# Two products' leading tiles taken in step behind a norm, in a two-model transformer kernel

**Profiler page.** The page is one execution under the profiler, slowest core; times in us unless marked ns, Lnnn a source line. Parts: engine busy times, 40 slices in busy tenths (PEclk is TensorE's granted clock), DMA queues, the critical chain, the costliest instruction groups (busy, mean ns, idle before and its releaser), DMA issues. The chain is left out here.

```text
span 3239.2 us, 59844 instructions
## 1 busy us (share of the span) xinstructions
PE 3021.6 (93%) x25438; PEld 2402.3 (74%) x25438; DVE 1839.7 (57%) x2665; ACT 1393.1 (43%) x2369; POOL 668.7 (21%) x542
## 2 busy tenths in 40 slices
PE   8979999999979999999999999889688888799999
PEld 6757788887756788887668888667477777588887
DVE  6665533445666543446675737474466767457464
ACT  6455322235465422234464424345465655344242
POOL 1000311212000311212001101133275746011010
PEclk9989999999989999999999999989899999899999
DMA  4101333232101333232012323325310111133232
GB/s 149 52 8 61 103 98 96 93 96 80 59 12 58 99 98 95 94 97 75 7 53 92 113 82 102 106 94 199 134 46 30 49 36 42 45 94 111 81 98 82
DMA packets 82344, 260.72 MB, mean 80 GB/s; under 512 B 9632, under 2 KB 13216, under 8 KB 81824
## 3 DMA queue, kind: packets, MB, share of 16 engines
q1 hardware_dynamic: 71424, 235.39, 22.9%
q10 hardware_dynamic: 10656, 21.50, 1.8%
HBM read 235.89 MB, written 20.97 MB: 79 GB/s over the span
## 5 line engine op out<-in xcount | busy, mean ns | idle before, releaser
L1728 DVE TENSOR_TENSOR mlp_w_lo<-mlp_ring,mlp_w_hi 128x1024 fp32r<-128x1024 f32 (+1 forms) x211 | 251.6, 1193 | 569.2 <-ACT mlp_w_hi L1705 569.1
L1705 ACT ACTIVATE mlp_w_hi<-mlp_ring 128x1024 fp32r<-128x1024 f32 (+1 forms) x211 | 213.3, 1011 | 638.7 <-PE ps L1663 638.7
L1728 DVE TENSOR_TENSOR ffn_w_lo<-ffn_ring,ffn_w_hi 128x1024 fp32r<-128x1024 f32 (+3 forms) x172 | 224.1, 1303 | 433.2 <-ACT ffn_w_hi L1705 433.2
L1705 ACT ACTIVATE ffn_w_hi<-ffn_ring 128x1024 fp32r<-128x1024 f32 (+3 forms) x172 | 187.3, 1089 | 475.4 <-PE ps L1663 474.9
L1662 PE MATMUL ps<-mlp_more_parts,mlp_w_hi 128*128 128x512 f32 x952 | 372.0, 391 | 0.0
L1661 PE MATMUL ps<-tiles_parts,mlp_w_hi 128*128 128x512 f32 x832 | 329.8, 396 | 1.1 <-issue 1.1
L1661 PE MATMUL ps<-ffn_x_parts,ffn_w_hi 128*128 128x512 f32 x792 | 312.6, 395 | 18.1 <-DVE ffn_x_parts L2446 14.2
L1663 PE MATMUL ps<-tiles_parts,mlp_w_lo 128*128 128x512 f32 x832 | 327.8, 394 | 0.0
L1661 PE MATMUL ps<-mlp_more_parts,mlp_w_hi 128*128 128x512 f32 x760 | 306.2, 403 | 15.2 <-DVE mlp_more_parts L1784 8.4
L1663 PE MATMUL ps<-ffn_x_parts,ffn_w_lo 128*128 128x512 f32 x792 | 310.4, 392 | 0.0
L1662 PE MATMUL ps<-ffn_x_parts,ffn_w_hi 128*128 128x512 f32 x792 | 310.2, 392 | 0.0
(11 more groups left out here) (504 smaller groups left out, 6156.9 us busy)
## 6 DMA issues: line engine op xcount, KB each, us to landing
ffn_ring<-in_w_ffn_up SPq DMA_DIRECT2D x88, 512.0 KB, 3.5
mlp_ring<-in_w_up SPq DMA_DIRECT2D x64, 512.0 KB, 3.6
mlp_ring<-in_w_down SPq DMA_DIRECT2D x64, 512.0 KB, 3.5
rwkv_keep<-ffn_ring ACTq DMA_DIRECT2D x64, 256.0 KB, 2.5
sq<-rwkv_keep SPq DMA_DIRECT2D x64, 256.0 KB, 3.1
ffn_ring<-in_w_ffn_down SPq DMA_DIRECT2D x16, 768.0 KB, 4.1
in_ring<-in_w_in SPq DMA_DIRECT2D x22, 512.0 KB, 3.6
mlp_ring<-in_w_in SPq DMA_DIRECT2D x22, 512.0 KB, 3.5
```

The source lines that it names most:

```text
L1705: nc.scalar.activation(w.w_hi[:, n % SPLIT, 0:width], w.ring[:, ring_place(n), 0:width], ACT.Copy).then_inc(s["w_hi_ready"], 1)
L1728: nc.vector.tensor_tensor(w.w_lo[:, n % SPLIT, 0:width], w.ring[:, ring_place(n), 0:width], w.w_hi[:, n % SPLIT, 0:width].bitcast(F32), AL ...
```

**Old kernel.**

| what | before |
|---|---|
| time, median of 3 runs (lowest to highest) | 3240.27 us (3227.36 to 3241.3) |
| profiled execution: own time, span | 3240.95 us, 3239.2 us |
| TensorE matmul busy | 3021.6 us (93%) |
| VectorE busy | 1839.7 us (57%) |
| ScalarE busy | 1393.1 us (43%) |
| GpSimd busy | 668.7 us (21%) |
| mean granted TensorE clock | 0.973 of full |

**Reference program.**

```python
# first block, twice (l = 0, 1)
y = rms_norm(x, in_norm_g[l]) @ w_in[l] + b_in[l]         # gates and 22 tiles of 128 outputs
...                                                       # three mixers
x = x + concat([m_out, h_out, s_out]) @ w_out[l]
x = x + square(relu(rms_norm(x, mlp_norm_g[l]) @ w_up[l])) @ w_down[l]
gate = sigmoid(rms_norm(x, ple_norm_g[l]) @ w_ple_gate[l])
x = x + gate * rms_norm(p[l] @ w_ple_proj[l], ple_post_norm_g[l])
# second block, layer 0
qkv = rms_norm(x, norm_tok[0]) @ swa_w_qkv[0]             # 12 tiles of 128 outputs
...                                                       # attention, conv FFN, then an RWKV layer and its FFN
```

**Modification.**

`in_step` becomes a number, the count of inputs left for the second round, instead of a flag. The two old users keep 4. The gates' product in front of `w_in` (both layers) and `w_qkv` get 3: TensorE now does inputs 0 to 4 of the first tile, 0 to 4 of the second, 5 to 7 of the first, and 5 to 7 of the second. For `w_in` the first tile is the gates' and the second the first of `w_in`. What follows a tile, the sum of squares among it, stands behind that tile's last input as before.

```diff
 LATE = 4
+GATED_LATE = 3
...
-    def __init__(self, weights, base, tiles, ks, rhs, arrived, parts=1, after_first=None, on_act=None, on_dve=None, on_pool=None, last=0, in_step=False, urgent=False):
+    def __init__(self, weights, base, tiles, ks, rhs, arrived, parts=1, after_first=None, on_act=None, on_dve=None, on_pool=None, last=0, in_step=0, urgent=False):
...
                 lin, t, part = slots[n]
-                early = lin.ks - LATE
+                early = lin.ks - lin.in_step
                 if lin.in_step and t == 0:
                     for first, last in ((0, early), (early, lin.ks)):
                         products(n, first, last)
                         products(n + 1, first, last)
...
-    first = Linear(a["w_gates"], layer, 1, DT, normed.rhs, normed.arrived, 1, {0: normed.sums}, act, dve, last=1)
+    first = Linear(a["w_gates"], layer, 1, DT, normed.rhs, normed.arrived, 1, {0: normed.sums}, act, dve, last=1, in_step=GATED_LATE)
...
-    prep.linear = Linear(a["w_qkv"], 0, QKV_TILES, DT, normed.rhs, normed.arrived, 1, {t: beside(t) for t in range(QKV_TILES)}, on_act, on_dve, last=1)
+    prep.linear = Linear(a["w_qkv"], 0, QKV_TILES, DT, normed.rhs, normed.arrived, 1, {t: beside(t) for t in range(QKV_TILES)}, on_act, on_dve, last=1, in_step=GATED_LATE)
...
-        linears.append(added_to_x(nc, m, a[f"w_ffn_down{n}"], layer * DT, tiles, source, in_step=True))
+        linears.append(added_to_x(nc, m, a[f"w_ffn_down{n}"], layer * DT, tiles, source, in_step=LATE))
...
-                      in_step=which == "r")
+                      in_step=LATE if which == "r" else 0)
```

More of the change, by code:

```diff
@@ L1852, in first_steps, with added_to_x @@
     return steps_of(lambda parts, eng, s, t: parts.act(eng, s, t)), steps_of(lambda parts, eng, s, t: parts.dve(eng, s, t))
-def added_to_x(nc, m, weights, base, ks, source, then=None, parts=1, in_step=False):
+def added_to_x(nc, m, weights, base, ks, source, then=None, parts=1, in_step=0):
     def on_dve(dve, s, lin, t):
```

**Outcome.** New time over old: 1.0018, so close to no change.

The changed kernel is slower. Its median is 3242.39 us against 3237.93 us for the kernel before (20 runs of each), 4.5 us apart; the ratio on record, with its own estimate and interval, is 1.0018 (95%: 1.001 to 1.0027), which is 5.8 us (3.2 to 8.7). The profiled execution took 3247.37 us, with a span of 3245.5 us against 3239.2.

A forecast was written before the change was run, and what follows sets the result against it. The prediction took the kernel as bound by the matrix engine, busy for 93% of its span. Its terms, -2.5 (first gate) - 0.3 (second gate) + 1.2 (start), sum to about -1.6 us: 3238.5 us, range 3226 to 3243.

The forecast's parts named there:

- a gain of 0.3 us behind the second gate: At `w_qkv`: the small product behind the second tile needs the first tile's eviction, the reciprocal comes no earlier; gain 0.3 us.
- The first gate: First layer: about 2 us of the 4.2 us wait go, tiles end earlier, fourth tile's weights stay at 768.2; gain 2.5 us.
- the 4 us by which both tiles were to end earlier: First layer's gate: eight inputs' worth of work precedes the last input, so both tiles end some 4 us earlier.
- The kernel's start: First product: nothing gained, sum of squares 3.3 us later, fourth tile's weights at 36.3, wanted at 35.1; loss 1.2 us.
- The slower way that was named: All three products: the later sum of squares delays every following eviction by its full 3.3 us, nothing gained; about 3250 us.

**Why the prediction was wrong.**

**The level was hit by chance, the direction was not.** Forecast were 1.6 us of gain, 3238.5 us with a range of 3226 to 3243. Measured were 3242.39 us, inside the range, but 5.8 us (3.2 to 8.7) of loss against a kernel before whose median over 20 runs is 3237.93 us. The range was as wide as the scatter of single runs, and it started from a median of three that lay 2.3 us higher.

**The main cause.** Behind the second gate, TensorE finishes both leading tiles of `w_qkv` and then waits 3.5 us in front of the first rotation matmul (a small matmul beside the product), which needs the first tile evicted; the granted clock falls to half at that wait. From the first `w_qkv` matmul to the next stage the changed kernel took 205.7 and 205.9 us in two profiles, 199.4 before. Of these 6.3 us, 1.7 are waiting (2.4 and 3.5 us in place of 4.2), 2.9 are matmuls slowed by the clock behind the second wait, and 1.6 are a further fall of the clock at the sixth tile, whose cause stays open. With the rotation put one tile later in both kernels, the change brought the tenth rotation 3.4 us earlier and not 6.2 us later (1.8 earlier and 4.6 later without the fall at the sixth tile).

**The step that failed: "a gain of 0.3 us behind the second gate".** The prediction saw that the small product behind the second tile needs the first tile's eviction, and took the eviction to come at the old time, so that TensorE's lead would only be lost in waiting. Two things were wrong.

- The eviction came 2.2 us later (20.5 us behind the first `w_qkv` matmul, before 18.3). The prediction put the sum of squares at its old time, but it ended 1.5 us later (15.0 us, before 13.5): five more inputs stand ahead of it, some 3.5 us of matmuls (15 at 0.23 us, an estimate), and only 1.8 us of waiting went. The other 0.7 us was not in the prediction at all. ScalarE splits the next weights ahead of the root, can begin only when the first tile has been used, and then loads a table for 1.28 us; with the first tile finished 2.9 us later, the root had to wait for that.
- A wait was charged with its own length alone. Two waits of 2.4 and 3.5 us replace one of 4.2, which is 1.7 us more; but the clock fell at each, and the third tile with its rotation took 9.2 us and not 6.3. With the second wait filled by matmuls whose results nobody reads, the clock stayed up and the stretch was 2.9 us shorter.

**The first gate: right mechanism, gain too large.** Forecast were 2.5 us: part of the wait goes, and the fourth tile's weights, hanging on the reciprocal, take back some. Measured were 1.1 us (146.89 us for the product, before 148.03), and 146.84 with the gates alone in step. The wait that stayed behind the fifth input was 2.4 us as forecast. The term that was too large is the 4 us by which both tiles were to end earlier: of a wait of 4.2 us, 1.8 go when 2.4 stay. They ended 2.5 us earlier, and the rest of that is the clock, which fell for 3.4 us there and for 6.8 before. The fourth tile's weights, forecast at their old time, came 1.5 us later, and the wait for them cost 1.1 us. (The sum of squares of before, read as ending at 759.4 us, ended at 760.3; 759.4 is the start of the next tile's matmuls.) The same code without the change took 147.43 us in one more profile, so part of the 1.1 us is how long the clock happened to stay down.

**The kernel's start: right.** Forecast were 1.2 us of loss, measured 1.4 (147.33 us for the product, before 145.95): the second tile's weights come no earlier than the late inputs, and the later sum of squares makes TensorE wait for the fourth tile's weights.

**The slower way that was named was not the one that happened.** It had the late sum delay every eviction in all three products, for about 3250 us. With the gates alone in step the whole time is level (ratio 1.0002, 0.9994 to 1.0011): start and first gate cancel, and the loss stands behind the second gate.

**What stays open.** Whole times scatter too much to split 5.8 us among the places: `w_qkv` alone in step gave +2 us (-1 to +5), where its trace shows 3.5. The changed kernel, run a second time beside the kernel before, lost 3.6 us (0.3 to 7.1); with the rotation a tile later (-2 to +4) or the gates alone in step (-2 to +4) the interval holds both a loss and a gain. How long the clock stays down is not settled either: 6.8 us at the same 3.5 us wait in both profiles of the changed kernel, 3.4 us with `w_qkv` alone in step. Nor is a further fall at the sixth tile, where small matmuls stand: it costs 1.6 us and came in both profiles of the changed kernel, but also with the wait filled, and without the change when the rotation stood a tile later.

**What to carry to other kernels.**

Taking two tiles in step moves work in front of a late input, but also delays the first tile; list everything that hangs on the first tile (eviction scale, buffers for the next weights, small products that read it) and find out which comes first in TensorE's program behind the pair. Where such a reader stands right behind the pair, move it back by a tile in the same step, or the wait is only moved: here that made the way from the first `w_qkv` matmul to the next stage 7.7 us shorter than with the change alone, in one trace of each; a gain over the kernel before could not be told in whole time. Price a wait of TensorE with the clock behind it: here a wait of 3.5 us drew 2.9 and 3.0 us of slower matmuls behind it in two profiles and 1.6 in a third.

**What the runs showed of the hardware.**

- At each wait of 2.4 us for the second tile's weights the clock was granted at half for 3.4 us (first and second gate of the changed kernel, 0.83 over 10 us in each; the same in every other profile with such a wait). At the wait of 1.1 us for the fourth tile's weights it did not fall: it is 1.00 from 760 to 770, which holds that wait, and 1.00 from 770 to 780.
- Two waits of 2.4 and 3.5 us, 11 us apart, brought two falls of the clock, where one of 4.2 us brought one. That the clock follows how busy the array has been, between two levels, is also what the Trainium skill says (TensorE: Matmul & The Clock Gate, "Part 1: The HAM clock gate"); the windows here agree, with 1.00 behind the filled wait and 0.66 and 0.71 behind the empty one.
- Work whose result nobody reads can pay: 3.59 us of it in place of a wait made the following tile with its rotation 2.9 us faster in the trace. In whole time this could not be told from nothing (ratio to before 1.0009 with it, 1.0011 without).
